# A decoder block's output projection, from four column groups to seven block products

## The chip, the core and the metric

The kernel runs on one core of a Trainium2 chip. A core has five engines that run side by side, each working through its own list of instructions in order: TensorE (PE in the profile; it multiplies matrices), VectorE (DVE), ScalarE (ACT), GpSimd (POOL) and SyncE (SP, which here only issues DMAs). They meet through semaphores: one instruction raises a counter when it ends, another waits until the counter has reached a number. Operands lie in the on-chip memory SBUF, in 128 partitions; TensorE's results go to PSUM, eight banks of 128 x 512 float32. The metric is the device time of one execution in microseconds (us), lower is better.

## The reference

One decoder layer over 512 tokens of width 1024. The input is normalised and projected; a sparse attention mixer and a state-space mixer each give 512 channels; both are projected to 1024 channels, gated and added; one last projection, the residual and a final RMS norm follow. The change is in the last three lines:

```python
branch_a = (o_nsa * silu(gate_nsa)) @ w_proj_nsa          # 512 -> 1024
branch_b = (o_s5 * silu(gate_s5)) @ w_proj_s5             # 512 -> 1024
merged = sigmoid(mg_a) * branch_a + sigmoid(mg_b) * branch_b
x = x + merged @ w_out                                    # 512 tokens, 1024 x 1024
return x * rsqrt(mean(x * x) + eps) * final_g
```

## The kernel before

**Products in three.** Every large matrix product is made in float32 accuracy from three fast products. A float32 operand is split into a high part, which ScalarE or VectorE makes by copying it to the short format fp32r, and a low part, whole minus high, which GpSimd or VectorE makes by a subtraction. `mm3` then runs hi x lo, lo x hi and hi x hi into one PSUM bank; these are the lines L1089, L1090 and L1091, and a bank is full after three matmuls for each 128 rows of the contraction.

**Weights.** They come in blocks of at most 128 x 1024 elements. SP loads a block into one of three buffers `raw`; ScalarE makes its high part (`split_hi`, L787) into one of two buffers `w_hi`; GpSimd makes its low part in four instructions of 128 x 256 (L736) into `w_lo`. Then TensorE may use the block. The order of the blocks is the list of `weight_blocks`, and each engine walks that list.

**The merge stage.** For each dp of 0 to 3, TensorE makes eight banks: B (two channel tiles of `branch_b`), MB (their gate), A and MA (the same for `branch_a`); from dp = 1 on in that order. B and A take 12 matmuls of 128 x 512 each, MB and MA 24. ScalarE takes tanh of each gate bank (L1048). VectorE multiplies it with the B bank (L1908) and the A bank (L1913), adds both (L1502), copies the high part of `merged` to `m_hi` (L1918) and subtracts the low part into `m_lo` (L1919), for channel tile d = 0 to 7.

**The output projection.** Tokens are four tiles of 128. `WA0` to `WA3` are columns 0 to 511 of `w_out`, one bank a token tile, in 96 matmuls of 128 x 512; `W2` is columns 512 to 767 and `W3` columns 768 to 1023, in 96 matmuls of 128 x 256 each. The eight blocks of `w_out` run through the same three `raw` and two `w_hi` buffers as all others.

**The end.** VectorE adds a filled bank to the residual `r_sb` (L1929); ScalarE sums its squares (L1058); VectorE multiplies by the gain `gfin` (L1936). For each of the four `W3` tiles, ScalarE takes the root (L1075), VectorE inverts it in three small instructions, and the halves of the row are scaled by ScalarE (L1079) and VectorE (L1960, L1961) and stored.

No planner is at work: what an engine does is the order in which the program is written.

## Time and profile before

| | us |
|---|---|
| median of three runs (431.71 to 432.31) | 431.74 |
| the profiled execution | 431.85 |
| its span, from the first to the last instruction | 430.0 |
| TensorE busy | 412.2 (96%) |
| VectorE busy | 264.7 (62%) |
| ScalarE busy | 204.2 (47%) |
| GpSimd busy | 202.8 (47%) |

The span is cut into 40 slices of 10.75 us in part 2 of the page; each digit is the busy share of a slice in tenths. TensorE's digits stand at 9 from the third slice to the end. VectorE's fall from 7 to 9 in the attention stage to 1 to 4 from slice 23 on, where the merge stage starts; GpSimd's stay at 5 and 6 there. The part named 4 follows the chain of work that ended last; a line's share there is what it holds of the span, waits included.

### The profile page before, as it was taken

Reading aid. Unit: us, or ns where it says so; the run is one execution under the profiler, and the core shown is the slowest. Engines: PE = TensorE matmul, PEld = TensorE weight load, DVE = VectorE, ACT = ScalarE, POOL = GpSimd, SP = SyncE. Lnnn points to the kernel's source line nnn. Section 1 sums busy time; section 2 is a strip of 40 time slices with the busy share of each in tenths; the row PEclk is TensorE's granted clock in tenths of the full one; section 3 lists DMA queues with packets and bytes.
Section 4 is the critical chain, followed back from the end, with each engine's and each line's share of the span. In section 5 each row is a group of like instructions: output and inputs, shape, how many; then the busy total and the mean of one; then the engine's idle time right before and its main releaser. Section 6 shows DMA issues by size and latency. Waiting matters only on the chain.

```text
span 430.0 us, 7479 instructions
## 1 busy us (share of the span) xinstructions
PE 412.2 (96%) x2768; PEld 339.7 (79%) x2768; DVE 264.7 (62%) x633; ACT 204.2 (47%) x402; POOL 202.8 (47%) x261
## 2 busy tenths in 40 slices
PE   5899999999999999899999999999999999999994
PEld 5788887888778877677787878788788878878994
DVE  2769998799989999998989711321331331331444
ACT  6744587823434667877756532212222222231533
POOL 0364352464269712227152465665665565565630
PEclk9999999999999999999999999999999999999998
DMA  8995992623931455101010127542333333233105
GB/s 286 147 257 163 152 277 71 189 78 98 291 62 40 99 93 156 50 1 24 28 51 2 49 58 273 159 112 88 96 99 96 99 98 99 98 98 99 49 3 194
DMA packets 71747, 48.19 MB, mean 112 GB/s; under 512 B 20368, under 2 KB 67104, under 8 KB 71712
## 3 DMA queue, kind: packets, MB, share of 16 engines
q1 hardware_dynamic: 71408, 47.39, 42.6%
q8 instruction: 22, 0.36, 0.4%
q10 hardware_dynamic: 304, 0.33, 0.2%
q14 instruction: 13, 0.11, 0.1%
HBM read 43.20 MB, written 4.19 MB: 110 GB/s over the span
## 4 chain that ended last, share of the span: by engine, by line
PE 66%; DVE 25%; issue 3%; ACT 3%; POOL 1%; DMA 1%; DVEq 0%; POOLq 0%; ACTq 0%
PE bank L1089 19%; PE bank L1091 18%; PE bank L1090 18%; DVE bank L1502 6%; DVE X L1502 5%; DVE prob L1841 3%; PE bank L1372 3%; PE bank L1393 3%; PE bank L1354 2%; DVE prob L1864 2%; DMA ident<-in_ident 1%; DVE X L1722 1%; DVE probT L1850 1%; PE bank L1385 1%; DVE flat_k L1676 1%
## 5 line engine op out<-in xcount | busy, mean ns | idle before, releaser
L736 POOL TENSOR_TENSOR w_lo<-raw,w_hi 128x256 fp32r<-128x256 f32 (+2 forms) x220 | 165.1, 782 | 141.7 <-ACT w_hi L787 130.6
L1089 PE MATMUL bank<-hT_lo,w_hi 128*128 128x512 f32 x288 | 114.9, 399 | 2.3 <-DVE hT_lo L1542 1.1
L1091 PE MATMUL bank<-hT_hi,w_hi 128*128 128x512 f32 x288 | 112.4, 390 | 0.0
L1090 PE MATMUL bank<-hT_hi,w_lo 128*128 128x512 f32 x288 | 112.2, 390 | 0.0
L787 ACT ACTIVATE w_hi<-raw 128x1024 fp32r<-128x1024 f32 (+2 forms) x56 | 58.5, 1044 | 65.8 <-PE bank L1091 65.0
L1089 PEld LDWEIGHTS bank<-hT_lo,w_hi 128*128 128x128 f32 x288 | 54.0, 188 | 16.0 <-issue 3.0
L1091 PEld LDWEIGHTS bank<-hT_hi,w_hi 128*128 128x128 f32 x288 | 54.1, 188 | 11.6
L1090 PEld LDWEIGHTS bank<-hT_hi,w_lo 128*128 128x128 f32 x288 | 54.1, 188 | 10.3
L999 ACT ACTIVATE prob<-prob,nmax 128x128 f32<-128x128 f32 (+2 forms) x64 | 35.1, 552 | 11.4 <-DVE nmax L1841 11.3
L1048 ACT ACTIVATE tmp<-bank 128x512 f32<-128x512 f32 x16 | 9.5, 597 | 60.0 <-PE bank L1091 57.6
L1913 DVE SCALAR_TENSOR_TENSOR tmp<-tmp,bank 128x512 f32<-128x512 f32 x8 | 5.5, 688 | 49.6 <-ACT tmp L1048 49.6
L1908 DVE SCALAR_TENSOR_TENSOR tmp<-tmp,bank 128x512 f32<-128x512 f32 x8 | 5.5, 688 | 47.3 <-ACT tmp L1048 37.5
L1841 DVE CUSTOM_DVE_ANT_0 prob<-bank,causal 128x128 f32<-128x128 f32 (+2 forms) x64 | 27.2, 485 | 3.0 <-PE bank L1354 2.9
L1864 DVE TENSOR_SCALAR prob<-prob,coef,gate 128x128 f32<-128x128 f32 (+2 forms) x64 | 28.1, 491 | 0.9
L1089 PE MATMUL bank<-w_lo,m_hi 128*128 128x256 f32 (+1 forms) x80 | 26.3, 329 | 1.0 <-POOL f_lo L736 0.6
L1090 PE MATMUL bank<-w_hi,m_lo 128*128 128x256 f32 (+1 forms) x80 | 26.0, 326 | 0.0
L1091 PE MATMUL bank<-w_hi,m_hi 128*128 128x256 f32 (+1 forms) x80 | 26.0, 326 | 0.0
L1372 PE MATMUL bank<-ident,prob 128*128 128x128 f32 x160 | 22.4, 278 | 1.3 <-DVE probT L1850 1.2
L1502 DVE TENSOR_TENSOR bank<-X,bank 128x512 f32<-128x512 f32 (+4 forms) x42 | 22.2, 528 | 1.5
L1372 PEld LDWEIGHTS bank<-ident,prob 128*128 128x128 f32 x160 | 17.7, 140 | 6.1 <-issue 2.8
L1393 PEld LDWEIGHTS bank<-probT,v_tok 128*64 128x64 f32 x288 | 16.4, 137 | 6.8 <-issue 4.1
L1393 PE MATMUL bank<-probT,v_tok 128*64 128x128 f32 (+1 forms) x288 | 20.3, 288 | 0.7 <-DVE probT L1850 0.3
(253 smaller groups left out, 749.1 us busy)
## 6 DMA issues: line engine op xcount, KB each, us to landing
raw<-in_w_in SPq DMA_DIRECT2D x28, 512.0 KB, 3.8
raw<-in_w_in SPq DMA_DIRECT2D x16, 256.0 KB, 3.9
raw<-in_w_out SPq DMA_DIRECT2D x8, 512.0 KB, 3.7
x_sb<-in_x SPq DMA_DIRECT2D x4, 512.0 KB, 5.2
raw<-in_w_proj_s SPq DMA_DIRECT2D x4, 512.0 KB, 3.4
raw<-in_w_proj_nsa SPq DMA_DIRECT2D x8, 256.0 KB, 4.0
r_sb<-in_x SPq DMA_DIRECT2D x1, 2048.0 KB, 8.6
out<-r_sb SPq DMA_DIRECT2D x7, 256.0 KB, 2.3
```

The costliest lines, as they stand in the source:

```text
L736: ins = nc.gpsimd.tensor_tensor(lo[:, ks, cs], whole[:, ks, cs], hi[:, ks, cs].bitcast(F32), ALU.subtract)
L787: nc.scalar.activation(split_views(name)[0], view(raw, k % NRAW, dims), ACT.Copy)\
L999: nc.scalar.activation(pi, pi, ACT.Exp, scale=-1.0, bias=nmax[:, s % 4, g, k:k + 1], accum_out=den[:, s % 4, g, k:k + 1]).then_inc(e_done, 1)
L1048: drain(nc.scalar.activation(tmp[:, 0, :], bk(f"{kind}{d}")[:, :], ACT.Tanh, scale=0.5), f"{kind}{d}")
L1089: nc.tensor.matmul(dst, w[0], x[1], start=first, stop=False, skip_group_check=True)
L1090: nc.tensor.matmul(dst, w[1], x[0], start=False, stop=False, skip_group_check=True)
L1091: return nc.tensor.matmul(dst, w[0], x[0], start=False, stop=last, skip_group_check=True)
L1372: ins = nc.tensor.transpose(bk(job)[:, col:col + P], prob[:, w % 4, g, c + P * kt:c + P * kt + P], ident[:, :])
L1393: ins = nc.tensor.matmul(o[DH * g:DH * g + DH, P * at[0][0]:P * at[0][0] + n], v_tok[:, kt, b, DH * g:DH * g + DH], probT[:, 2 * (w % 2) + ...
L1502: link(V.tensor_tensor(o, x, y, op))
L1841: drain(V.tensor_tensor_reduce(prob[:, s % 4, g, c:c + n], bk(job)[:, c:c + n], causal[:, T - n:T], 1.0, 3.0e38, ADD, ALU.min, nmax[:, s % ...
L1864: V.tensor_scalar(pi, pi, coef[:, s % 4, g, k:k + 1], gate[:, i, HPG * g + r, 1 + b:2 + b], MUL, MUL)\
```

## The change

The output projection is done as a 2 x 2 block product in seven block products instead of eight. `merged` is cut into token halves and channel halves, `w_out` into four blocks of 512 x 512. Each of the products P1 to P7 is 256 tokens x 512 channels x 512 columns: 24 matmuls of 128 x 512, in two token tiles t and two halves of the contraction. Their order is P1, P7, P2, P6, P4, P5, P3. P1, P2 and P3 use a block of `w_out` as it is; P7, P6, P4 and P5 use differences of blocks, made in place by VectorE. Left operands are the quarter blocks of `merged` and sums of them: a difference for d = 0 to 3, and for d = 4 to 7 three sums (`left_sums`).

The second operands are 14 pieces of 128 x 1024, two a product. ScalarE makes the high part of each (`high_part`). The low parts of pieces 3, 5, 7, 9 and 11 are made by VectorE in one instruction of 128 x 1024 (`low_part`), those of the other nine by GpSimd in four of 128 x 256. TensorE waits for the low part of each piece. A product's bank is added to one, two or three places of `r_sb`; P6 accumulates on P1's banks, P4 on P7's and the first tile of P3 on P5's. The last tile of P3 is cut into two halves of 256 columns.

In time, `left_sums(4)` and `left_sums(5)` and the combinations for P6 and P4 stand between VectorE's B and A products of dp = 3, those for P5 and P7 at the end of dp = 2; `left_sums(6)` and `left_sums(7)` stand behind d = 6 and d = 7. Four loads of 1 MB bring the blocks of `w_out` in during dp = 1 and 2, into buffers that are free by then.

```diff
--- before
+++ after
-    b += [(f"wa{n}", 1) for n in range(4)]
-    b += [(f"wo{q}_{h}", 1) for q in (2, 3) for h in range(2)]
+    b += [(f"wo{n}_{h}", 0) for n in ("11", "21", "22") for h in range(2)]
...
+PRODUCTS = ("P1", "P7", "P2", "P6", "P4", "P5", "P3")
...
+PIECE_PLACE = ("oT", "w0", "w1", "h0", "h1", "h2", "h3", "oT", "w0", "w1", "h0", "h1", "h2", "h3")
+PIECE_BEHIND = ("A7", "MA6", "MA7", "MA7", "MA7", "MA7", "MA7", "P1_1", "P1_1", "P7_1", "P7_1", "P2_1", "P2_1", "P6_1")
+LOW_ON_VECTOR = (3, 5, 7, 9, 11)
+LOW_ON_GPSIMD = tuple(p for p in range(14) if p not in LOW_ON_VECTOR)
...
+        COMBINED = ("P5", "P7", "P6", "P4")
...
+                if name in ("mgb2", "pa1", "mga3", "mgb4"):
+                    if name == "mgb2":
+                        sp.wait_ge(f_split, 4)
+                    w_out_block((0, 2, 3, 1)[("mgb2", "pa1", "mga3", "mgb4").index(name)])
...
+            for p in LOW_ON_GPSIMD:
+                (hi, lo), whole = piece_parts(p), piece_whole(p)
+                pl.wait_ge(piece_high, p + 1)
+                for part in range(4):
+                    k, cs = part // 2, slice(256 * (part % 2), 256 * (part % 2) + 256)
+                    ins = nc.gpsimd.tensor_tensor(lo[:, k, cs], whole[:, k, cs], hi[:, k, cs].bitcast(F32), ALU.subtract)
+                ins.then_inc(low_on_gpsimd, 1)
+                if p == 12:
+                    for k in range(4):
+                        pl.wait_ge(s4_high, k + 1)
+                        nc.gpsimd.tensor_tensor(s4_lo[:, k, :], merged_whole[4 + k][:, 0:256], s4_hi[:, k, :].bitcast(F32),
+                                                ALU.subtract).then_inc(s4_split, 1)
...
+            def high_part(p):
+
+                product = PRODUCTS[p // 2]
+                if product in PLAIN:
+                    name = f"wo{PLAIN[product]}_{p % 2}"
+                    ac.wait_ge(raw_full[block_at[name] % NRAW], raw_count[name])
+                else:
+                    ac.wait_ge(t_made, 2 * COMBINED.index(product) + p % 2 + 1)
+                wait_fill(ac, PIECE_BEHIND[p])
+                nc.scalar.activation(piece_parts(p)[0], piece_whole(p), ACT.Copy).then_inc(piece_high, 1)
...
+            for p in range(2, 7):
+                high_part(p)
...
+            for p in range(7, 13):
+                high_part(p)
...
+            ac.wait_ge(root_done, 3)
+            nc.scalar.activation(r_sb[:, 0, low], r_sb[:, 0, low], ACT.Copy, scale=rms[:, 3, 0:1]).then_inc(y_ready[0], 1)
+            root_and_scale(3, 1, 2, low, 1, y_ready[1])
...
+            def piece_products(product, half, t, dst, cols, first, last):
+
+                p = 2 * PRODUCTS.index(product) + half
+                wait_piece_low(pe, p)
+                w = piece_parts(p)
+                for kk in range(2):
+                    ins = mm3(dst, left_side(product, 2 * half + kk, t), [v[:, kk, cols] for v in w],
+                              first and kk == 0, last and kk == 1)
+                return ins
...
+            for product in ("P1", "P7"):
+                pe.wait_ge(m_split, 4)
+                for half in range(2):
+                    for t in range(2):
+                        job = f"{product}_{t}"
+                        if half == 0:
+                            open_bank(pe, job)
+                        ins = piece_products(product, half, t, bk(job)[:, :], every, half == 0, half == 1)
+                        if half == 1:
...
+            for job, cols in (("P3_1a", slice(0, 256)), ("P3_1b", slice(256, 512))):
+                open_bank(pe, job)
+                for half in range(2):
+                    ins = piece_products("P3", half, 1, bk(job)[:, 0:256], cols, half == 0, half == 1)
+                fill(ins, job)
...
+            def left_sums(d):
+
+                k, above, here = d - 4, merged_whole[d - 4], merged_whole[d]
+                s1, s2 = s_whole[:, 0, :], s_whole[:, 1, :]
+                tt(s1, above[:, 256:512], here[:, 256:512], ADD)
+                tt(s2, s1, above[:, 0:256], SUB)
+                split_sum(s_whole[:, :, :].rearrange("p a b -> p (a b)"), f_hi[:, k, :], f_lo[:, k, :]).then_inc(s_split, 1)
+                V.tensor_tensor(here[:, 0:256], here[:, 0:256], s2, SUB).then_inc(s4_made, 1)
+                ve.wait_ge(s_split, k + 1)
+                ve.wait_ge(s4_made, k + 1)
...
+            def right_combination(product):
+
+                n = COMBINED.index(product)
+                left, right, blocks_read = dict(P5=(b12, b11, (0, 2)), P7=(b22, b12, (3,)), P6=(b22, b11, ()), P4=(b21, b22, (1,)))[product]
+                for k in blocks_read:
+                    ve.wait_ge(b_blocks_in[k], 16)
+                if n:
+                    ve.wait_ge(t_made, 2 * n)
+                for h in range(2):
+                    ks = slice(2 * h, 2 * h + 2)
+                    V.tensor_tensor(piece_whole(2 * PRODUCTS.index(product) + h), left[:, ks, :], right[:, ks, :], SUB).then_inc(t_made, 1)
...
+            def low_part(p):
+
+                (hi, lo), whole = piece_parts(p), piece_whole(p)
+                ve.wait_ge(piece_high, p + 1)
+                V.tensor_tensor(lo, whole, hi.bitcast(F32), SUB).then_inc(low_on_vector, 1)
...
+                if dp == 3:
+                    left_sums(4)
+                    left_sums(5)
+                    right_combination("P6")
+                    right_combination("P4")
...
+                    whole = merged_whole[d]
+                    tt(whole, tmp[:, 3, :], tmp[:, 1 + d % 2, :], ADD)
+                    n = 256 if d < 4 else T
+                    ins = split_sum(whole[:, 0:n], m_hi[:, d, 0:n], m_lo[:, d, 0:n])
+                    if d < 4:
+                        ins = left_difference(d)
+                    ins.then_inc(m_split, 1)
                     ve.wait_ge(m_split, d + 1)
...
+                    if d == 6:
+                        left_sums(6)
+                if dp == 2:
+                    right_combination("P5")
+                    right_combination("P7")
...
+            left_sums(7)
+            low_part(3)
+            low_part(5)
+            ve.wait_ge(x_again, 16)
+            ve.wait_ge(gfin_in, 16)
+            for t in range(2):
+                add_product(f"P1_{t}", t, low)
+            low_part(7)
+            for t in range(2):
+                add_product(f"P7_{t}", 2 + t, high)
+            low_part(9)
+            for t in range(2):
+                add_product(f"P2_{t}", t, low, [(f"P1_{t}", 1)])
+            low_part(11)
...
+            add_product("P5_0", 2, high, [("P6_0", 2)])
+            inv = inverse(0, 2, 1, 5)
+            scaled_by_gain(2, high, inv, y_high_ready[2])
+            add_product("P5_1", 3, high, [("P6_1", 2)])
+            add_product("P5_1", 1, high, [("P6_1", 3)])
+            inv = inverse(1, 3, 1, 6)
+            scaled_by_gain(3, high, inv, y_high_ready[3])
+            add_product("P3_0", 0, high, [("P6_0", 3)])
+            add_product("P3_1a", 1, slice(512, 768), [("P5_1", 2)])
+            inv_0 = inverse(2, 0, 1, 7)
+            ve.wait_ge(fin_sq, 8)
+            V.scalar_tensor_tensor(out=fin_part[:, 0, 1:2], in0=ssq4[:, 1, 1:2], scalar=1.0 / D, in1=fin_part[:, 0, 1:2],
+                                   op0=MUL, op1=ADD).then_inc(part_done, 1)
+            ve.wait_ge(part_done, 2)
+            ts(fin_part[:, 1, 1:2], fin_part[:, 0, 1:2], -0.5, None, MUL)
+            add_product("P3_1b", 1, slice(768, 1024), [("P5_1", 2)])
+            scaled_by_gain(0, high, inv_0, y_high_ready[0])
+            inv = inverse(3, 1, 2, 9)
```

The order of the engines at two places, as the two programs issue it. First VectorE from the last B product (B7) of the merge stage. Before (`tmp<-tmp,bank5` and `bank6` are the A products of d = 6 and 7):

```order
L1908 SCALAR_TENSOR_TENSOR tmp<-tmp,bank2 128x512 [waits bank2_filled,bank4_drained]
L1913 SCALAR_TENSOR_TENSOR tmp<-tmp,bank5 128x512 [waits bank5_filled,bank7_drained]
L1502 TENSOR_TENSOR tmp<-tmp 128x512 [waits bank1_drained,bank5_drained]
L1918 CAST m_hi<-tmp 128x512 [waits dve_chain]
L1919 TENSOR_TENSOR m_lo<-tmp,m_hi 128x512 [waits dve_chain]
L1913 SCALAR_TENSOR_TENSOR tmp<-tmp,bank6 128x512 [waits bank6_filled,bank0_drained,merged_split]
L1502 TENSOR_TENSOR tmp<-tmp 128x512 [waits bank2_drained,bank6_drained]
L1918 CAST m_hi<-tmp 128x512 [waits dve_chain]
L1919 TENSOR_TENSOR m_lo<-tmp,m_hi 128x512 [waits dve_chain]
L1929 SCALAR_TENSOR_TENSOR r_sb<-bank1,r_sb 128x512 [waits gfin_in,bank1_filled,x_again,merged_split]
```

Now, from the same B product on (`m_01`, `m_4`, `m_5` are whole rows of `merged`, `s_whole` and `f_hi`, `f_lo` the left sums, `b11` and `b22` blocks of `w_out`):

```order
L2081 SCALAR_TENSOR_TENSOR tmp<-tmp,bank2 128x512 [waits bank2_filled,bank4_drained]
L1635 TENSOR_TENSOR s_whole<-m_01,m_4 128x256
L1635 TENSOR_TENSOR s_whole<-s_whole,m_01 128x256 [waits dve_chain]
L2039 CAST f_hi<-s_whole 128x512 [waits dve_chain]
L2040 TENSOR_TENSOR f_lo<-s_whole,f_hi 128x512 [waits dve_chain]
L2055 TENSOR_TENSOR m_4<-m_4,s_whole 128x256
L1635 TENSOR_TENSOR s_whole<-m_01,m_5 128x256 [waits s4_made,merged_combination_split]
L1635 TENSOR_TENSOR s_whole<-s_whole,m_01 128x256 [waits dve_chain]
L2039 CAST f_hi<-s_whole 128x512 [waits dve_chain]
L2040 TENSOR_TENSOR f_lo<-s_whole,f_hi 128x512 [waits dve_chain]
L2055 TENSOR_TENSOR m_5<-m_5,s_whole 128x256
L2069 TENSOR_TENSOR b22<-b22,b11 128x1024 [waits w_out_combination_made,s4_made,merged_combination_split]
```

Three more block differences stand behind this, then the A product of d = 6 with its four instructions, `left_sums(6)`, the A product of d = 7, and the following rows, the last of VectorE's `left_sums(7)` among them (`hT_lo` is where the low parts of pieces 3 and 5 go):

```order
L1635 TENSOR_TENSOR s_whole<-m_3,tmp 128x256 [waits merged_split]
L1635 TENSOR_TENSOR s_whole<-s_whole,m_3 128x256 [waits dve_chain]
L2039 CAST f_hi<-s_whole 128x512 [waits dve_chain]
L2040 TENSOR_TENSOR f_lo<-s_whole,f_hi 128x512 [waits dve_chain]
L2055 TENSOR_TENSOR tmp<-tmp,s_whole 128x256
L2075 TENSOR_TENSOR hT_lo<-b12,hT_hi 128x1024 [waits piece_high_done,s4_made,merged_combination_split]
L2075 TENSOR_TENSOR hT_lo<-raw,hT_hi 128x1024 [waits piece_high_done]
L2117 SCALAR_TENSOR_TENSOR r_sb<-bank1,r_sb 128x512 [waits bank1_filled,gfin_in,x_again]
L2117 SCALAR_TENSOR_TENSOR r_sb<-bank2,r_sb 128x512 [waits bank2_filled]
L2075 TENSOR_TENSOR oT_lo<-b22,oT_hi 128x1024 [waits piece_high_done]
```

Between the last B product and the first instruction of the projection stage VectorE had eight instructions before; it now has thirty-two, and the low part of piece 3 (the first `hT_lo`) is the thirty-third. Two of the 33 read PSUM (the A products); the other 31 have SBUF operands alone.

Second, TensorE in the projection. Before, between two blocks of WA:

```order
L1089 MATMUL bank4<-w_lo,m_hi 128x512
L1090 MATMUL bank4<-w_hi,m_lo 128x512
L1091 MATMUL bank4<-w_hi,m_hi 128x512
L1089 MATMUL bank1<-w_lo,m_hi 128x512 [waits merged_split,w_lo_done]
L1090 MATMUL bank1<-w_hi,m_lo 128x512
L1091 MATMUL bank1<-w_hi,m_hi 128x512
```

Now, between the two halves of product P7 (banks 3 and 4 are its two token tiles):

```order
L1209 MATMUL bank4<-w_lo,m_hi 128x512
L1210 MATMUL bank4<-w_hi,m_lo 128x512
L1211 MATMUL bank4<-w_hi,m_hi 128x512
L1209 MATMUL bank3<-hT_lo,m_hi 128x512 [waits piece_low_on_vector]
L1210 MATMUL bank3<-hT_hi,m_lo 128x512
L1211 MATMUL bank3<-hT_hi,m_hi 128x512
```

TensorE's second operand there came from GpSimd's list before and comes from VectorE's list now; the matmuls behind it stand in line.

## Rows read from the trace of the kernel before

**Rows 1.** The page: the chain that ended last, shares of the span by engine.

```profile
PE 66%; DVE 25%; issue 3%; ACT 3%; POOL 1%; DMA 1%; DVEq 0%; POOLq 0%; ACTq 0%
```

**Rows 2.** Chain of waits in order of time, the end: start us, us, what.

```profile
377.53 0.50 PE bank L1089
...
424.13 0.43 DVE r_sb L1929
```

**Rows 3.** Timeline of PE: start us, us, engine, line, operation, tiles, shape [idle <-releaser].

```profile
350.12 0.40 PE L1089 MATMUL bank<-hT_lo,w_hi 128*128 128x512 f32 x1
...
391.54 0.39 PE L1090 MATMUL bank<-w_hi,m_lo 128*128 128x512 f32 x1
...
392.90 0.39 PE L1090 MATMUL bank<-w_hi,m_lo 128*128 128x512 f32 x1
...
399.59 0.28 PE L1090 MATMUL bank<-w_hi,m_lo 128*128 128x256 f32 x1
...
400.31 0.28 PE L1090 MATMUL bank<-w_hi,m_lo 128*128 128x256 f32 x1
...
405.72 0.39 PE L1089 MATMUL bank<-w_lo,m_hi 128*128 128x256 f32 x1 [0.34 <-POOL w_lo L736]
...
412.34 0.36 PE L1089 MATMUL bank<-w_lo,m_hi 128*128 128x256 f32 x1 [0.60 <-POOL f_lo L736]
...
423.81 0.28 PE L1091 MATMUL bank<-f_hi,m_hi 128*128 128x256 f32 x1
```

**Rows 4.** Timeline of DVE in the merge stage and behind it.

```profile
361.86 0.69 DVE L1908 SCALAR_TENSOR_TENSOR tmp<-tmp,bank 128x512 f32<-128x512 f32 x1 [4.70 <-ACT tmp L1048]
372.74 0.69 DVE L1913 SCALAR_TENSOR_TENSOR tmp<-tmp,bank 128x512 f32<-128x512 f32 x1 [10.19 <-ACT tmp L1048]
373.46 0.69 DVE L1502 TENSOR_TENSOR tmp<-tmp 128x512 f32<-128x512 f32 x1
```

**Rows 5.** Timeline of POOL: low parts of blocks in the merge and projection stages.

```profile
346.15 3.79 POOL L736 TENSOR_TENSOR w_lo<-raw,w_hi 128x256 fp32r<-128x256 f32 x4 [1.70 <-ACT w_hi L787]
...
362.85 2.83 POOL L736 TENSOR_TENSOR w_lo<-raw,w_hi 128x256 fp32r<-128x256 f32 x4 [2.60 <-ACT w_hi L787]
...
400.87 4.80 POOL L736 TENSOR_TENSOR w_lo<-raw,w_hi 128x256 fp32r<-128x256 f32 x4 [2.61 <-ACT w_hi L787]
```

**Rows 6.** Groups of DVE instructions by line and shape: busy us, mean ns.

```profile
L1919 DVE TENSOR_TENSOR m_lo<-tmp,m_hi 128x512 fp32r<-128x512 f32 x8 | 8.9, 1107 | 0.3
L1918 DVE CAST m_hi<-tmp 128x512 fp32r<-128x512 f32 x8 | 6.8, 847 | 0.3
L1502 DVE TENSOR_TENSOR X<-X,bank 128x256 f32<-128x256 f32 x14 | 5.9, 421 | 0.5
L1901 DVE CAST z_hi<-z 128x512 fp32r<-128x512 f32 x4 | 1.5, 422 | 0.0
L1537 DVE TENSOR_TENSOR w_lo<-raw,w_hi 128x512 fp32r<-128x512 f32 x1 | 0.7, 683 | 0.0
```

**Rows 7.** One line of DVE, L1936: ns min/median/max, first and last start.

```profile
L1936 DVE TENSOR_TENSOR r_sb<-r_sb,gfin x3: 1225/1344/1757, 402.1 to 413.4; 128x1024 f32<-128x1024 f32 x3
```

**Rows 8.** Timeline of ACT and DVE behind the last matmul.

```profile
424.58 0.42 ACT L1058 ACTIVATE qr<-r_sb 128x256 f32<-128x256 f32 x1 [0.56 <-DVE r_sb L1929]
...
426.17 0.72 ACT L1079 ACTIVATE r_sb<-r_sb,rms 128x512 f32<-128x512 f32 x1 [0.75 <-DVE rms L1524]
426.92 0.40 ACTq L1082 DMA_DIRECT2D out<-r_sb  x1
```

**Rows 9.** A stretch behind the last matmul: us, busy of PE PEld DVE ACT POOL, PEclk, DMA, GB/s.

```profile
426.00:427.00 1.00, 0.00 (x0) 0.00 (x0) 0.88 (x3) 0.72 (x1) 0.00 (x0) 0.77 0.26 96
```

**Rows 10.** Timeline of PE at the program's start.

```profile
5.34 4.53 PE L1134 MATMUL bank<-ident 128*128 128x128 f32 x20
9.66 3.01 PE L1139 MATMUL bank<-ident,x_sb 128*128 128x128 f32 x24
```

**Rows 11.** DMA issues on the page: count, KB each, us to landing.

```profile
r_sb<-in_x SPq DMA_DIRECT2D x1, 2048.0 KB, 8.6
```

More of the change, by code:

```diff
@@ new lines, in _ @@
+            low, high = slice(0, 512), slice(512, 1024)
+            for p in range(2, 7):
+                high_part(p)
+            nc.scalar.activation(rms[:, 5, 2:4], ident[:, 0:2], ACT.Sqrt)
+            for p in range(7, 13):
+                high_part(p)
+            for k in range(4):
+                ac.wait_ge(s4_made, k + 1)
+                nc.scalar.activation(s4_hi[:, k, :], merged_whole[4 + k][:, 0:256], ACT.Copy).then_inc(s4_high, 1)
+            for t in range(2):
+                wait_drained(ac, f"P2_{t}")
+                square(t, low, 0)
@@ new lines, in _ @@
+            high_part(13)
+            for t in range(2):
+                wait_drained(ac, f"P4_{t}")
+                square(2 + t, low, 0)
+            for t in range(2):
+                wait_read(ac, f"P5_{t}", 1)
+                square(2 + t, high, 1)
+                root_and_scale(t, 2 + t, 1, low, 2, y_ready[2 + t])
+            wait_drained(ac, "P3_0")
+            square(0, high, 1)
+            ac.wait_ge(fin_sq, 7)
+            nc.scalar.activation(rms[:, 2, 0:1], ssq4[:, 0, 1:2], ACT.Sqrt, scale=1.0 / D, bias=fin_part[:, 0, 0:1]).then_inc(fin_sqrt, 1)
@@ new lines, in _ @@
+            for product in ("P2", "P6", "P4", "P5"):
+                if product == "P2":
+                    pe.wait_ge(m_split, KT)
+                if product == "P6":
+                    pe.wait_ge(s_split, 4)
+                for t in range(2):
+                    job = f"{product}_{t}"
+                    open_bank(pe, job)
+                    for half in range(2):
+                        ins = piece_products(product, half, t, bk(job)[:, :], every, half == 0 and product in ("P2", "P5"), half == 1)
+                    fill(ins, job)
@@ new lines, in _ @@
+            pe.wait_ge(s4_split, 4)
+            open_bank(pe, "P3_0")
+            for half in range(2):
+                ins = piece_products("P3", half, 0, bk("P3_0")[:, :], every, False, half == 1)
+            fill(ins, "P3_0")
+            for job, cols in (("P3_1a", slice(0, 256)), ("P3_1b", slice(256, 512))):
+                open_bank(pe, job)
+                for half in range(2):
+                    ins = piece_products("P3", half, 1, bk(job)[:, 0:256], cols, half == 0, half == 1)
+                fill(ins, job)
@@ new lines, in _ @@
+            times_gain(slice(0, 2), low)
+            for t in range(2):
+                add_product(f"P6_{t}", 2 + t, low)
+                add_product(f"P6_{t}", 2 + t, high, [(f"P7_{t}", 1)])
+                add_product(f"P6_{t}", t, high)
+            for t in range(2):
+                add_product(f"P4_{t}", 2 + t, low, [(f"P6_{t}", 1)])
+            ve.wait_ge(fin_sq, 4)
+            mean_so_far(slice(0, NT), ssq4[:, :, 0])
+            times_gain(slice(2, 4), low)
+            add_product("P5_0", 2, high, [("P6_0", 2)])
```

296 lines of the change are left out of this document (150 added, 146 removed).

## Prediction

> **What bounds the kernel now.** I read the page's chain first: two thirds of what ended last is TensorE, and no other engine comes near it once the attention stage is over [rows 1]. The chain in order of time gives the stage's ends: TensorE begins the output projection at 377.53, and VectorE's last residual, at 424.13, waits for its last matmul [rows 2]. The timeline of TensorE gives the prices: six matmuls of 128 x 512 lie between 391.54 and 392.90, so 0.2267 us each; six of 128 x 256 between 399.59 and 400.31, so 0.12 [rows 3]. The durations of single matmuls (0.39, 0.28) overlap and are no price. The same rows show that TensorE waits only twice in the projection, 0.34 and 0.60 us, for GpSimd's low parts. So this stage is bound by TensorE's number of columns, and what the change takes off is real; the question is what the engines that feed it do with more work.
>
> **What the change takes off.** Before: 96 matmuls of 512 columns and 192 of 256, 21.8 + 23.0 = 44.8 us, and with the waits and the ramps 46.6 from the first start (377.53) to the last end (423.81 + 0.28 = 424.09) [rows 2, 3]. After: 156 of 512 and 24 of 256, 35.4 + 2.9 = 38.2, with the last one's ramp 38.5. **-8.1**, if no operand is late.
>
> **Where an operand is late.** TensorE's second half of P7 needs the low part of piece 3, and this is the 33rd instruction in VectorE's list behind the product B7. TensorE would be there after 36 matmuls: 377.53 + 36 x 0.2267 = 385.7. P2 to P3 stand behind it in TensorE's list, so every microsecond that piece 3 is late moves the end.
>
> VectorE's list by rows of instructions that ran without GpSimd beside them [rows 6, 7]: a TENSOR_TENSOR of 256 columns 0.42, a CAST of 512 0.42, a TENSOR_TENSOR of 512 0.68, one of 1024 1.225 (the least of its three). A `left_sums` is 3 x 0.42 + 0.42 + 0.68 = 2.37, four of them 9.5; four block differences 4.9; the chains of d = 6 and 7 are 0.69 [rows 4] + 0.68 + 0.42 + 0.68 = 2.5 each; piece 3's low part 1.2. Sum 20.6, and 33 gaps of 0.03 (372.74 + 0.69 to 373.46 [rows 4]) 1.0. B7's product starts at 361.86 and takes 0.69 [rows 4]. It comes about 1.2 later now: GpSimd's low part for MB6 ended at 346.15 + 3.79 = 349.94, 0.2 before TensorE took it at 350.12 [rows 3, 5], and one of the block differences for P5 and P7 (1.225 each) now holds up its last instruction by about 1.0, the others that for MB7 by some 0.2. So VectorE alone would finish piece 3 at 361.86 + 0.69 + 1.2 + 20.6 + 1.0 = 385.3, just in time.
>
> But GpSimd is not idle there. The same CAST takes 0.847 while GpSimd makes low parts, against 0.422 without; the same TENSOR_TENSOR 1.107 against 0.683; the one of 1024 columns 1.757 against 1.225 [rows 6, 7]. The addition is 0.43, 0.42 and 0.53, whatever the length, and GpSimd's four instructions take 3.79 and 4.80 in place of 2.83 [rows 5]: the two engines take turns, instruction by instruction. Of the 33, 31 have only SBUF operands, as all of these have; the two that read PSUM I leave at 0.69. GpSimd has work all along, 32 instructions of the blocks mga6 and mga7 and of pieces 0, 1, 2, 4, 6 and 8, but for a gap of some 1.3 us before mga7, in which about 4 of the 31 run free. 27 x 0.425 = 11.5: piece 3 is done at 385.3 + 11.5 = 396.8, **+11.1** on TensorE's 385.7. Shorter waits for GpSimd's pieces 1 and 2 (GpSimd is slowed likewise, 0.9 to 1.7 for an instruction instead of 0.71) lie inside these 11.1, as TensorE would meet the wait for piece 3 anyway.
>
> No row shows an instruction of 256 columns beside GpSimd, and 12 of the 31 are such. If the price grew with length (0.42 x 1.107 / 0.683), each would lose 0.26 and the sum would fall by 12 x 0.165 = 2.0; if VectorE found gaps in GpSimd's list throughout, it would fall by the whole 11.5. I take the constant price, which two lengths in the rows show. The Trainium skill (SBUF — State Buffer, Who interferes with whom) says that the later of the two blocks for the whole of the other's instruction, and that two SBUF inputs are enough for it; by that the small instructions pay the full turn and the sum stands, by a split of bandwidth it would be the 2.0 lower.
>
> **The clock.** Of the 11.1 TensorE loses some 4 earlier and waits about 7 in one piece. Behind its last matmul, idle since 424.09, the granted clock is 0.77 in the stretch 426 to 427 and so has begun to fall to its lower level [rows 3, 9]. The wait for piece 3 is a longer idle than that, so the projection would resume at 1.2 GHz. No row shows how long this lasts in mid-program. At the start 20 transposes took 4.53 us where 24 like them took 3.01 behind [rows 10]: 2.0 us lost, though the granted clock is recorded as full there. Bounds 0 and 2.0; I take the middle, **+1.0**, since that record speaks against the upper end. The Trainium skill (TensorE: Matmul & The Clock Gate, Why this matters for your kernels) asks for no long idle between bursts of matmuls, since the clock then returns to half; by that there is a price at all, and zero is the less likely end.
>
> **The end.** Before, the last DMA is issued 2.83 us after the last matmul (426.92 - 424.09) [rows 3, 8]. Now ScalarE scales tile 0 (0.72) ahead of the last root: +0.7. And VectorE falls behind TensorE from P5 on: from the add of P5_0 to that of P3_1b it has four adds of 0.69 and one of 0.42, two gain scalings of 512 columns (0.75 each, estimated from neighbours of 0.69), and three inversions that each wait for a square, a root and 0.75 of small instructions (about 1.6, 1.6 and 0.9 [rows 8]), with the small ones of the mean 9.2 us, where TensorE needs 24 x 0.2267 + 24 x 0.12 = 8.3. It also starts some 0.6 late, behind the squares of P4. Together **+2.2**; bounds 0.7 (VectorE keeps pace) and 3.0.
>
> **At no cost.** Four loads of 1 MB join SP's queue; 2 MB landed in 8.6 us [rows 11], so a block behind one of them comes some 4 us later, and blocks are loaded two blocks, some 10 us, ahead. If that cover went, a block would be a few us late once. ScalarE's 14 high parts and four small ones stand in a stage in which it mostly waits. The extra differences for d = 0 to 3 lengthen VectorE's chain by less than the 10 us that it waits for each product [rows 4].
>
> **Sum.** 431.85 - 8.1 + 11.1 + 1.0 + 2.2 = 438.05 against the profiled execution, which is 0.1 above the median: **437.9**, 1.4% slower.
>
> **Rivals.**
> 1. The price per turn grows with length, or more of VectorE's list runs free: 2.0 to 4 us less wait, 434 to 436. For it: the unknown above. Against: the two lengths that are shown.
> 2. Faster: VectorE gets its turns mostly in GpSimd's gaps, piece 3 comes with at most 3 us of delay in all and the clock stays up. Then the 1.2 of the merge stage and about 1.1 for GpSimd's pieces 1 and 2 are left: 431.85 - 8.1 + 2.3 + 2.2 = 428.3, and 426 without the lag at the end. For it: alone, VectorE is done at 385.3. It decides if piece 3 is in by 390.7 (8.1 - 2.2 - 0.9 = 5.0 behind 385.7), that is, with at most 12 of the 31 instructions held up. Against: GpSimd has 32 instructions waiting in that time.
> 3. The same mechanism at half strength: piece 3 at about 391.5, 431 to 432.7, no change that can be told.
> 4. More than forecast: after the half-rate stretch or through pieces 5 and 7, which VectorE makes next, TensorE waits again, 440 to 442. Against: pieces 5 and 7 have 2.6 us and more between need and need.
>
> **Chances.** Forecast 0.48, rival 1 0.15, rival 4 0.07: slower 0.70. Rival 3: 0.06. Rival 2: 0.24. A measurement of this kernel tells about 0.2% (0.9 us) from no change. Range 428.3 to 440.5; it leaves out rival 2's lower part and most of rival 4. The likeliest case's own range is 435 to 440.
>
> **What would show it.** In the profile after: one wait of TensorE of 6 to 8 us between the halves of P7, put down to VectorE; L2069 and the 256-column instructions near 1.7 and 0.85 us each; a stretch of 1.2 GHz behind that wait; no wait of over 0.5 us from P2 on; and 4.5 to 6 us from the last matmul to the last DMA issue in place of 2.83. The forecast is wrong if TensorE runs through P7 with waits of less than 4 us, or if the wait there is put down to GpSimd or ScalarE.

## The result, and the profile after

The changed kernel takes 438.76 us (median of 4 runs, 438.7 to 438.8) against 431.85 for the kernel before in the same comparison (4 runs, 431.71 to 432.31): a ratio of 1.0158, 95% interval 1.014 to 1.0176. It is slower, by 1.6%; 437.9 us was predicted. The profiled execution took 438.78 us with a span of 436.6; before it was 431.85 with 430.0. One execution of the fifth experiment below, of 817.65 us, was disturbed; the median there is that of its other three (434.98 counts the disturbed one in), and its timelines come from one more execution of the same kernel.

The page after, part 1 (busy us, share of the span, instructions):

```profile
PE 408.6 (94%) x2660; PEld 331.1 (76%) x2660; DVE 313.0 (72%) x684; ACT 210.2 (48%) x406; POOL 219.7 (50%) x269
```

TensorE is busy for 3.6 us less, VectorE for 48 us more. What TensorE waits for in the projection, from the view of waits (us in total, times, longest):

```profile
PE bank L1209 <- DVE hT_lo L2075: 6.4, 1, 6.4
PE bank L1209 <- POOL w_lo L847: 1.8, 2, 1.0
```

Before, there were two short waits for GpSimd [rows 3]. There are two such now as well (1.8 us in all), and a new one of 6.4 us for a low part that VectorE makes. The timeline of TensorE after (start us, us, ..., idle before and its releaser in brackets) shows where:

```profile
379.09 0.47 PE L1209 MATMUL bank<-oT_lo,m_hi 128*128 128x512 f32 x1
...
383.04 0.50 PE L1209 MATMUL bank<-w_lo,m_hi 128*128 128x512 f32 x1 [0.95 <-POOL w_lo L847]
...
386.91 0.47 PE L1209 MATMUL bank<-w_lo,m_hi 128*128 128x512 f32 x1 [0.85 <-POOL w_lo L847]
...
396.34 0.80 PE L1209 MATMUL bank<-hT_lo,m_hi 128*128 128x512 f32 x1 [6.42 <-DVE hT_lo L2075]
...
397.36 0.63 PE L1211 MATMUL bank<-hT_hi,m_hi 128*128 128x512 f32 x1
397.79 0.63 PE L1209 MATMUL bank<-hT_lo,m_hi 128*128 128x512 f32 x1
...
401.14 0.40 PE L1211 MATMUL bank<-hT_hi,m_hi 128*128 128x512 f32 x1
401.38 0.40 PE L1209 MATMUL bank<-hT_lo,m_hi 128*128 128x512 f32 x1
...
428.65 0.28 PE L1211 MATMUL bank<-hT_hi,oT_hi 128*128 128x256 f32 x1
```

The projection starts at 379.09, 1.56 later than before [rows 2]. Each half of P1 and P7 is 12 matmuls, 2.72 us; the rest of the distance between these starts is what TensorE lost: 1.23 at 383.04, 1.15 at 386.91, 6.71 at 396.34. From there the starts are 0.43 apart until 401.14 and 0.23 behind it. The granted clock in the same stretch (us, busy of PE, PEclk, DMA, GB/s):

```profile
393.00:394.00 1.00, 0.00 (x0) 1.00 0.61 236
394.00:395.00 1.00, 0.00 (x0) 0.62 0.01 2
395.00:396.00 1.00, 0.00 (x0) 0.50 0.00 0
...
400.00:401.00 1.00, 1.00 (x4) 0.50 0.06 16
401.00:402.00 1.00, 1.00 (x5) 0.97 0.00 0
```

The clock falls to half (1.2 GHz) during the wait, and stays there for 4.7 us of work behind it. From 396.34 to the last end at 428.93 TensorE took 32.59 us; 120 x 0.2267 + 24 x 0.12 + 0.16 for the last one's ramp is 30.24. The lower clock cost 2.35, if the prices of before [rows 3] hold here; the 105 matmuls that start between 402.07 and 425.89 are 0.2269 apart, so they do.

VectorE's list behind B7 (timeline, as above), which answers to [rows 4, 6, 7]:

```profile
362.55 0.69 DVE L2081 SCALAR_TENSOR_TENSOR tmp<-tmp,bank 128x512 f32<-128x512 f32 x1 [5.06 <-ACT tmp L1142]
363.15 0.42 DVE L1635 TENSOR_TENSOR s_whole<-m 128x256 f32<-128x256 f32 x1
363.60 0.95 DVE L1635 TENSOR_TENSOR s_whole<-s_whole,m 128x256 f32<-128x256 f32 x1
...
371.03 6.62 DVE L2069 TENSOR_TENSOR b<-b 128x1024 f32<-128x1024 f32 x4
377.57 0.68 DVE L2091 SCALAR_TENSOR_TENSOR tmp<-tmp,bank 128x512 f32<-128x512 f32 x1
...
386.99 1.02 DVE L1635 TENSOR_TENSOR tmp<-tmp 128x512 f32<-128x512 f32 x1
388.04 0.85 DVE L2039 CAST m_hi<-tmp 128x512 fp32r<-128x512 f32 x1
...
390.08 0.83 DVE L1635 TENSOR_TENSOR s_whole<-m,tmp 128x256 f32<-128x256 f32 x1
...
394.71 1.57 DVE L2075 TENSOR_TENSOR hT_lo<-b,hT_hi 128x1024 fp32r<-128x1024 f32 x1
```

Behind B7's row at 362.55 no row until 396.28 has an idle in brackets: VectorE is never without work, and nearly every instruction is 0.33 to 0.54 longer than its like that runs alone, most of them 0.41 to 0.44. Of the 31 with SBUF operands alone, four show the short time.

The end, from the timelines of VectorE, ScalarE and its DMA queue; it answers to [rows 8]:

```profile
430.24 0.42 DVE L2117 SCALAR_TENSOR_TENSOR r_sb<-bank,r_sb 128x256 f32<-128x256 f32 x1
...
431.12 0.70 ACT L1199 ACTIVATE r_sb<-r_sb,rms 128x512 f32<-128x512 f32 x1
...
433.50 0.41 ACTq L1202 DMA_DIRECT2D out<-r_sb  x1
```

The last residual starts 1.31 behind the last matmul's end (before: 0.04), and the last DMA is issued 4.57 behind it (before: 2.83). So 1.27 of the 1.74 that the end grew by is VectorE's lag; 0.47 comes behind that add, where the last root now waits for the scaling of 0.70.

### The profile page after: what moved, and what is told of

Read it like the earlier page. It is cut to its first block and busy times, and to the rows that moved or that the text cites. A ratio compares the mean times of both kernels' runs of the same rounds, so it can differ in the third digit from the quotient of the medians.

```text
span 436.6 us, 7364 instructions
## 1 busy us (share of the span) xinstructions
PE 408.6 (94%) x2660; PEld 331.1 (76%) x2660; DVE 313.0 (72%) x684; ACT 210.2 (48%) x406; POOL 219.7 (50%) x269
## 5 line engine op out<-in xcount | busy, mean ns | idle before, releaser
L806 POOL TENSOR_TENSOR w_lo<-raw,w_hi 128x256 fp32r<-128x256 f32 (+2 forms) x192 | 146.3, 793 | 124.4 <-ACT w_hi L868 113.2
L868 ACT ACTIVATE w_hi<-raw 128x1024 fp32r<-128x1024 f32 (+2 forms) x49 | 51.0, 1042 | 47.1 <-PE bank L1211 46.4
L1635 DVE TENSOR_TENSOR X<-X,bank 128x256 f32<-128x256 f32 (+7 forms) x47 | 19.6, 417 | 1.6
L1983 DVE COPY probT<-bank 128x384 f32<-128x384 f32 (+1 forms) x24 | 14.3, 597 | 4.2 <-PE bank L1492 4.2
L2117 DVE SCALAR_TENSOR_TENSOR r_sb<-bank,r_sb 128x512 f32<-128x512 f32 (+1 forms) x20 | 12.4, 655 | 3.6 <-PE bank L1211 3.6
```

Of the source, the lines that this page charges most:

```text
L806: ins = nc.gpsimd.tensor_tensor(lo[:, ks, cs], whole[:, ks, cs], hi[:, ks, cs].bitcast(F32), ALU.subtract)
L868: nc.scalar.activation(split_views(name)[0], view(raw, k % NRAW, dims), ACT.Copy)\
L1635: link(V.tensor_tensor(o, x, y, op))
L2117: drain(V.scalar_tensor_tensor(out=r, in0=bk(job)[:, 0:cols.stop - cols.start], scalar=0.125, in1=r, op0=MUL, op1=ADD), job)
```

## The experiments

The theory: GpSimd and VectorE take turns, instruction by instruction, so VectorE's list behind B7 takes 33.7 us and piece 3 is late. The rivals: the list is late by its length, start or order alone; GpSimd or ScalarE is what TensorE waits for; the lower clock has another cause. The medians of the kernel before were 431.81 to 431.86 in all comparisons.

**1. GpSimd held back.** Does GpSimd's work beside it make VectorE late?

```diff
                 pl.wait_ge(piece_high, p + 1)
+                if p == 4:
+                    pl.wait_ge(low_on_vector, 1)
```

> GpSimd's low parts of pieces 4, 6 and 8 wait until VectorE has made that of piece 3; nothing is left out. Theory (the two engines take turns, so VectorE's list is late because GpSimd works beside it): from 386.8 on VectorE runs alone, its nine instructions from d = 7's sum to piece 3's low part take 5.65 us (0.69, 0.42, 0.68, 0.42, 0.42, 0.42, 0.68, 0.42, 1.225 and eight gaps of 0.03) in place of 9.29 (386.99 to 396.28). Piece 3 is done at 392.65, TensorE's wait at P7 falls from 6.42 to about 2.8 us, and its clock does not fall. GpSimd's piece 4 is then late by about 1 us at P2. Time about 433.7 us. Rival (the list is late by its own length and start, the turns cost little): piece 3 still at about 396, pieces 4 and 6 late behind it, 439 to 442 us.

Measured: 436.76 us (ratio 1.0113, 1.0096 to 1.013). VectorE's timeline, the same instructions as above from 386.99 on:

```profile
387.51 0.69 DVE L1637 TENSOR_TENSOR tmp<-tmp 128x512 f32<-128x512 f32 x1
388.24 0.43 DVE L2041 CAST m_hi<-tmp 128x512 fp32r<-128x512 f32 x1
...
389.43 0.42 DVE L1637 TENSOR_TENSOR s_whole<-m,tmp 128x256 f32<-128x256 f32 x1
...
391.92 1.23 DVE L2077 TENSOR_TENSOR hT_lo<-b,hT_hi 128x1024 fp32r<-128x1024 f32 x1
```

and TensorE's:

```profile
393.21 0.50 PE L1211 MATMUL bank<-hT_lo,m_hi 128*128 128x512 f32 x1 [2.81 <-DVE hT_lo L2077]
...
398.09 0.65 PE L1211 MATMUL bank<-hT_lo,m_hi 128*128 128x512 f32 x1 [1.87 <-POOL hT_lo L849]
```

The same nine instructions take 387.51 to 393.15, 5.64 us, where 5.65 was expected and 9.29 were needed beside GpSimd. So the turns are shown to cost 3.65 us in this stretch alone, and the wait falls to the 2.81 expected. The time missed by 3.1: GpSimd's piece 4, made late beside VectorE's pieces 5 and 7 (4.64 us), held TensorE for 1.87 instead of 1; behind this second wait the clock did fall (0.61 in 398 to 399, 0.50 until 401), which I had not counted on and which cost 1.7 us (27.52 needed from 398.09 on, 29.23 taken); and the merge stage ended 0.5 later in this execution (the projection starts at 379.60, not 379.09).

**2. The wait filled.** Does the idle itself lower the clock?

```diff
+                    if (product, half) == ("P7", 1):
+                        open_bank(pe, "P2_0")
+                        for _ in range(28):
+                            nc.tensor.matmul(bk("P2_0")[:, :], left_side("P7", 0, 0)[0], piece_parts(2)[0][:, 0, every],
+                                             start=True, stop=True, skip_group_check=True)
```

> 28 matmuls of 128 x 512 into a bank that is free, 6.35 us at full clock, stand between the halves of P7, where TensorE waits 6.42 us; their result is overwritten by P2. Theory (the idle itself lowers the clock, and the lower clock then costs 2.35 us: 32.59 us from the resumption at 396.34 to the last end at 428.93, against 120 x 0.2267 + 24 x 0.12 + 0.16 = 30.24): granted clock 1.00 from 390 to 401, the first eleven matmuls of the second half about 0.23 apart in place of 0.43, time 438.8 - 2.35 = 436.4. Rival (the lower clock comes from elsewhere, or the matmuls' weight loads and reads hold up VectorE): 438.8 or more.

Measured: 437.03 us (1.0121, 1.0106 to 1.0136). TensorE's timeline and its granted clock:

```profile
396.81 0.50 PE L1209 MATMUL bank<-hT_lo,m_hi 128*128 128x512 f32 x1 [0.20 <-DVE hT_lo L2080]
```

```profile
396.00:397.00 1.00, 0.80 (x4) 1.00 0.00 0
```

The clock stays at 1.00, and from the resumption to the last end (427.19) TensorE needs 30.38 us in place of 32.59: 2.21 us were the clock's. The gain in time is 0.5 less, as everything from the merge stage on stood some 0.4 later in this execution (386.91 in after is 387.29 here). Work that computes nothing made the kernel 1.7 us faster. The Trainium skill (TensorE: Matmul & The Clock Gate, Why this matters for your kernels) advises against idle stretches between matmuls for this reason, and the two traces agree.

**3. The order by need, for piece 3 alone.** VectorE makes piece 3's low part ahead of `left_sums(6)`.

```diff
                     if d == 6:
+                        low_part(3)
                         left_sums(6)
...
             left_sums(7)
-            low_part(3)
             low_part(5)
```

> Only piece 3's low part moves: VectorE makes it behind the split of d = 6, ahead of left_sums(6), where it stood behind left_sums(7). Theory (one list that is too long, so the wait moves to the next operand that it makes): no wait at P7; piece 5 comes 1.6 us later than piece 3 did, at 398.0, and TensorE, which wants it at 389.9 + 2.72 + 1.36 = 394.0, waits 4.0 us there; the clock, which fell 4.7 us after TensorE went idle, stays up or falls just at the end. Last matmul at 398.0 + 26.2 = 424.2: about 434.0 us (436 if the clock falls). Rival (piece 3 alone was late, the rest of the list has time): the wait goes whole, 438.8 - 6.4 - 2.35 = 430.

Measured: 435.93 us (1.0094, 1.0079 to 1.0109). TensorE's timeline and clock:

```profile
384.00 0.50 PE L1209 MATMUL bank<-w_lo,m_hi 128*128 128x512 f32 x1 [1.78 <-POOL w_lo L847]
...
398.25 0.50 PE L1209 MATMUL bank<-hT_lo,m_hi 128*128 128x512 f32 x1 [3.31 <-DVE hT_lo L2075]
```

```profile
398.00:399.00 1.00, 0.75 (x3) 1.00 0.00 0
399.00:400.00 1.00, 1.00 (x5) 0.85 0.07 16
400.00:401.00 1.00, 1.00 (x3) 0.50 0.00 0
...
403.00:404.00 1.00, 1.00 (x5) 0.94 0.00 0
```

The wait has moved from piece 3 to piece 5, which comes at 398.25 (398.0 expected): the rival, that piece 3 alone was late, is out. The clock fell here too, but only after TensorE had resumed: by the shares in PEclk it was at half from 399.7 to 403.1, and TensorE lost 1.7 us. So the upper figure (436) applied. The wait at 384.00 is 0.8 longer than in the change: GpSimd's block for piece 1 takes 4.88 us in place of 4.09, as the long low part of piece 3 now stands beside it. (Two readings in the expectations are off. In the change the clock fell 4.3 us after TensorE went idle, at 394.2, not 4.7. And the 3.9 us in a later expectation was read from whole microseconds; 3.4 is right.)

**4. The block differences early, four at a time.** They go into dp = 1 and 2, where VectorE waits for 5 to 10 us.

```diff
+                if dp == 2:
+                    right_combination("P6")
+                    right_combination("P4")
                 if dp == 3:
                     left_sums(4)
                     left_sums(5)
-                    right_combination("P6")
-                    right_combination("P4")
...
-                if dp == 2:
+                if dp == 1:
                     right_combination("P5")
                     right_combination("P7")
```

> The eight block differences (right_combination) move into stretches in which VectorE waits: those for P5 and P7 to the end of dp = 1, those for P6 and P4 between the B and A products of dp = 2. Same work. Theory (VectorE's list between B7 and piece 3 is too long once each instruction pays its turn with GpSimd): the 6.6 us of four differences leave that list; A6 runs as soon as ScalarE's tanh is there, at about 372.9 in place of 377.57, and piece 3 is done 18.7 us behind that, at 391.6. TensorE, which no longer waits for late B and A banks (about 1.2), is there at 388.7 and waits 2.9 us, its clock does not fall; last matmul at 391.6 + 30.24 = 421.8, 7.1 us earlier than 428.93: about 431.7 us. Rival (the differences collide with GpSimd in dp = 1 and 2 too and hold up B and A banks there): two thirds of it at most, 434 to 436 us.

Measured: 439.17 us (1.0174, 1.0151 to 1.0197), no better than the change itself; both forecasts fell, and the rival's mechanism was the right one, stronger than it said. GpSimd's and TensorE's timelines (the profiled execution took 440.77 us, the longest of four, 438.29 to 440.77):

```profile
331.90 9.20 POOL L806 TENSOR_TENSOR w_lo<-raw,w_hi 128x256 fp32r<-128x256 f32 x8 [4.66 <-ACT w_hi L868]
```

```profile
324.51 0.50 PE L1209 MATMUL bank<-hT_lo,w_hi 128*128 128x512 f32 x1 [1.76 <-POOL w_lo L806]
338.40 0.50 PE L1209 MATMUL bank<-hT_lo,w_hi 128*128 128x512 f32 x1 [2.72 <-POOL w_lo L806]
...
397.62 0.80 PE L1209 MATMUL bank<-hT_lo,m_hi 128*128 128x512 f32 x1 [4.64 <-DVE hT_lo L2075]
```

VectorE was free there, but its partner in the turns was not: GpSimd needs 9.20 us for two blocks that take 5.6 alone, TensorE waits for them twice, and the clock falls behind the second wait (0.50 from 339 to 342). The wait for piece 3 is 1.8 us shorter and paid for twice over.

**5. The differences early, a pair at a time.** Behind d = 3, B4, B5 and B6.

```diff
+                    if d in (4, 5, 6):
+                        right_combination(("P7", "P6", "P4")[d - 4])
...
-                if dp == 2:
+                if dp == 1:
                     right_combination("P5")
-                    right_combination("P7")
```

> The four pairs of block differences go one pair at a time into VectorE's waits: P5's behind d = 3, P7's behind B4, P6's behind B5, P4's behind B6. Same work. Theory (each of VectorE's long instructions holds up one of GpSimd's; four in a row, as in the run with all eight early, made GpSimd's block 3.1 us longer, 8.72 against 5.6 for two blocks, while it had 2.2 to 2.6 us of idle before a block): two in a row fit, no TensorE wait of over 0.5 us in dp = 2 and 3, A6 at about 372.9, piece 3 18.7 us behind that at 391.6, TensorE there at 388.5, a wait of 3.1 us, and a stretch of lower clock behind it that costs 1.7 (3.9 us of it followed a wait of 3.3). Last matmul ends at 423.5, 5.4 earlier than 428.93: about 433.3 us. Rival (any difference in those stages costs TensorE what it saves later): 437 us or more.

Measured: 434.70 us (1.0065, 1.0049 to 1.0082). The same kernel was run and profiled once more:

> The spread differences alone, unchanged, for a readable profile: its time was 434.98 where 433.3 was expected. By the theory either the wait at P7 is 1.5 us longer than 3.1, with GpSimd beside VectorE for longer, or the lower clock costs more than 1.7. One time near 435 us.

It took 434.46. GpSimd's timeline, two of its four blocks beside a pair, and TensorE's:

```profile
323.93 4.49 POOL L806 TENSOR_TENSOR w_lo<-raw,w_hi 128x256 fp32r<-128x256 f32 x4 [1.92 <-ACT w_hi L868]
...
358.09 4.54 POOL L806 TENSOR_TENSOR w_lo<-raw,w_hi 128x256 fp32r<-128x256 f32 x4 [3.04 <-ACT w_hi L868]
```

```profile
328.51 0.47 PE L1209 MATMUL bank<-oT_lo,w_hi 128*128 128x512 f32 x1 [0.72 <-issue]
...
362.73 0.47 PE L1209 MATMUL bank<-oT_lo,w_hi 128*128 128x512 f32 x1 [0.86 <-issue]
...
392.23 0.79 PE L1209 MATMUL bank<-hT_lo,m_hi 128*128 128x512 f32 x1 [4.63 <-DVE hT_lo L2075]
```

A pair adds up to 1.7 us to a block (4.49 and 4.54 against 2.82 alone). Two of the four pairs cost TensorE nothing; the other two do. The trace gives the waits of 0.72 and 0.86 to issue, but each ends 0.1 us behind the end of GpSimd's block (328.42 and 362.63), so these are waits for GpSimd, and the forecast that none over 0.5 would be left in dp = 2 and 3 fell there. The same instructions as in the fourth run, at most one stage later, are 4.5 us faster: how many stand beside one of GpSimd's blocks is what differs. The forecast was 1.4 us low. In the profiled execution (1.2 above the forecast) piece 3 came 0.6 later than expected, with A6 at 374.73 and not 372.9, TensorE was there 1.1 earlier than expected, and the lower clock behind the wait of 4.63 that both made, not 3.1, cost 2.1 instead of 1.7.

**6. VectorE's order by need, and both edits together.**

```diff
                     if d == 6:
                         left_sums(6)
+                        low_part(3)
...
-            left_sums(7)
-            low_part(3)
             low_part(5)
...
                 add_product(f"P1_{t}", t, low)
+            left_sums(7)
             low_part(7)
```

> Only VectorE's order behind A6 changes, to the order in which TensorE needs things: left_sums(6), piece 3's low part, A7 and the split of d = 7, piece 5's low part, the two P1 adds, then left_sums(7) and piece 7. Theory (same list, same turns; the waits are what comes late at its place): piece 3 at 387.9, no wait at P7; d = 7 at 392.3 and piece 5 at 394.0, just in time for P2; left_sums(7) at 400.1, which P6 wants at 398.05: a wait of 2 to 2.5 us at P6, with 0 to 1.5 for the clock. Last matmul at 422.6 to 424.1: 432.4 to 433.9 us. Rival (the length of the list decides, not its order): the sum of waits stays near 6, 437 to 439 us.

> Both edits together. Theory: A6 at 372.9, left_sums(6) done at 381.6, piece 3 at 383.2 (needed at 387.5), d = 7 at 387.0 (390.2), piece 5 at 388.7 (391.6), left_sums(7) at 394.8 (395.7), piece 7 at 396.4 (397.0): TensorE waits nowhere over 1 us behind the merge stage, the granted clock stays at 1.00, projection from 378.4 in 38.5 + 0.6 + the gap of 0.5, last matmul at 418.0. With the 9.85 us that stood between last matmul's end and the whole time (438.78 - 428.93): 427.9 us, faster than before. Rival (GpSimd's low parts become the bound once VectorE is early, as it pays the same turns): waits of 2 to 4 us for GpSimd in the projection, 430 to 433 us.

Measured: the order alone 433.42 us (1.0037, 1.0022 to 1.0051); with the pairs 429.17 us (0.9945, 0.9927 to 0.9963; 5 runs, four of them 429.05 to 429.18, one 431.20), faster than the kernel before. With the order alone, the trace shows one wait for VectorE in the projection, 0.91 for piece 7 (another of 0.48, given to issue, ends 0.1 behind VectorE's add of P5_0, on whose bank TensorE goes on with P3); `left_sums(7)`, for which 2 to 2.5 were expected, was just in time (its low part ends at 398.04, P6 starts at 398.09):

```profile
400.65 0.50 PE L1209 MATMUL bank<-oT_lo,f_hi 128*128 128x512 f32 x1 [0.91 <-DVE oT_lo L2075]
```

With both, the projection starts at 379.19 and has one wait, for GpSimd:

```profile
385.17 0.47 PE L1209 MATMUL bank<-w_lo,m_hi 128*128 128x512 f32 x1 [0.38 <-POOL w_lo L847]
```

Behind 386 the granted clock stays at 1.00, and the last matmul ends at 418.21 (418.0 expected): the rival, that GpSimd becomes the bound, is out. VectorE's work is the same as in the change, and most of it still pays its turn (19 of the 29 instructions with SBUF operands alone from B7 to piece 7's low part); it stands where TensorE hardly waits for it. Of the 1.3 us that the forecast missed, 1.1 are the end: the last scaling ends 5.66 behind the last matmul in place of 4.57 (5.87 with the order alone), because VectorE lags behind a TensorE that no longer waits.

**7. The end.** The last half tile's add ahead of tile 0's inversion, once in the change itself and once with both edits, there with the gain product of tiles 2 and 3 behind the add of P5_0 as well.

```diff
-            inv_0 = inverse(2, 0, 1, 7)
+            add_product("P3_1b", 1, slice(768, 1024), [("P5_1", 2)])
...
-            add_product("P3_1b", 1, slice(768, 1024), [("P5_1", 2)])
+            inv_0 = inverse(2, 0, 1, 7)
```

> Only the end of VectorE's list changes: the add of the last half tile (P3_1b) stands ahead of the inversion for tile 0 in place of behind it. Theory (the end is VectorE's own lag: the add started at 430.24, 1.31 us behind the last matmul's end): the add starts at 429.0, tile 0's inversion is done at 430.5 in place of 429.83 and delays ScalarE's scaling of tile 0; the last scalings start at 432.3 in place of 432.75, 438.76 - 0.45 = 438.3 us. Rival (ScalarE sets the end, with two squares, two roots and two scalings behind the last matmul): no change, 438.6 to 438.9 us.

> The run with both order edits (429.17 us), and two moves in VectorE's last list: the P3_1b add ahead of tile 0's inversion, as in the run on the end (it gave 438.76 - 438.14 = 0.62), and the gain product of tiles 2 and 3 (1.72 us at 409.70, ahead of the P5_0 add at 411.34, while the square that follows that add leaves VectorE idle for 0.79) behind that add. Theory (behind the last matmul VectorE's own lag, 5.66 us from 418.21 to the last scaling's end at 423.87, is the bound now that TensorE does not wait): P5_0's add starts at 409.70 in place of 411.34, the gain product covers the 0.79 of idle, so some 0.8 of it is won, and 0.6 from the other move: 427.8 us. Rival (ScalarE's squares and roots are the bound there): 0.6 at most, 428.6 or more.

Measured: 438.14 us (1.0146, 1.0131 to 1.0161) and 428.08 us (0.9915, 0.9901 to 0.9928; 5 runs, 428.04 to 428.29). VectorE's timeline in the latter, whose last matmul ends at 418.32:

```profile
410.10 0.69 DVE L2117 SCALAR_TENSOR_TENSOR r_sb<-bank,r_sb 128x512 f32<-128x512 f32 x1 [0.33 <-PE bank L1211]
...
418.35 0.42 DVE L2117 SCALAR_TENSOR_TENSOR r_sb<-bank,r_sb 128x256 f32<-128x256 f32 x1 [0.42 <-PE bank L1211]
...
422.05 0.75 DVE L2144 SCALAR_TENSOR_TENSOR r_sb<-r_sb,rms,gfin 128x512 f32<-128x512 f32 x1
```

The last scaling ends 4.48 behind the last matmul in place of 5.66, and the last add now waits for TensorE. VectorE's lag is part of the end, then: with both edits, reordering its list paid 1.1 us, where 1.4 were expected. In the change itself the median is 0.6 lower, where 0.45 was expected, but that is within the 0.9 us that the prediction allows for a measurement; its profile shows the end shorter by 0.27 (4.30 behind the last matmul in place of 4.57), so the rival is not out there. This version is 3.7 us, 0.85%, faster than the kernel before.

## Why the prediction came out as it did, step by step

- **-8.1, TensorE's columns: as forecast.** From 379.09 to 428.93 are 49.84 us; less 9.09 lost in the three waits and 2.35 to the clock, 38.40 remain (38.5 forecast, 46.56 before). The 9.09 and the 2.35 were found with the same prices, so this alone is no test; the run with both edits of the sixth experiment is one: its projection takes 39.01 (379.19 to 418.21) with 0.53 lost at its one wait, so 38.48.
- **+11.1, piece 3: as forecast in place, cause and size.** TensorE resumed at 396.34, 10.6 behind the 385.7 at which it would have been there; piece 3 was expected at 396.8. Of that, 1.56 is the late start, 1.23 and 1.15 the waits for pieces 1 and 2, 6.71 the wait at P7. B7 stands 0.7 later than before, not 1.2, but the delay itself is as forecast, for the stage ahead of it stands earlier: GpSimd's block at 346.15 before [rows 5] is here at

```profile
345.58 4.77 POOL L806 TENSOR_TENSOR w_lo<-raw,w_hi 128x256 fp32r<-128x256 f32 x4 [1.69 <-ACT w_hi L868]
```

  That is 0.57 earlier, so from there to B7 1.26 were lost. Some 0.4 of the 0.57 was gained in dp = 0 and 1, where GpSimd's blocks beside VectorE take 3.52 in place of 3.74 (at 307.35, and 307.72 before); the prediction had no such term. The count of 27 instructions that pay out of 31 is what the trace has, and its instructions of 256 columns that pay took 0.83 to 0.96 in place of 0.42, so the price is the constant one and rival 1's (0.68) is out. That they pay a turn that doesn't shrink with their length is what the Trainium skill (SBUF — State Buffer, Who interferes with whom) leads one to expect; the trace agrees in that. The price is smaller, though, than the 0.71 that one of GpSimd's instructions takes alone (2.83 for four [rows 5]), so a wait for the whole of the other's instruction is not what the rows show. The first experiment took the turns away in the last nine instructions and their 3.65 us went with them; for the other instructions the durations are the evidence.
- **+1.0, the clock: missed, and outside its bounds of 0 and 2.0.** The lower clock cost 2.35 (2.21 by the run that kept it up). The step that failed is the reading of the program's start [rows 10], from which the bound came. The view of windows shows a clock of 1.00 there, and I took the middle of the bounds because of it; but the trace's list of clock levels begins only at 10.12 us, and 1.00 is what the view prints where the list has no entry. The rate of the transposes (the number in brackets, in a stretch ahead of that entry and one behind it) tells more:

```profile
6.00:7.00 1.00, 1.00 (x7) 1.00 1.02 418
11.00:12.00 1.00, 1.00 (x12) 1.00 0.83 203
```

  The first 23 start 0.213 apart, those behind 10.2 us 0.109, so the lower level held there until 10.1 and cost 2.4, more than the 2.0 that I read from the first 20. In the rows of after the granted clock is 0.50 from the resumption until 401.1, 4.7 us of work with starts 0.43 apart in place of 0.227. Mechanism right, size off by 1.35. That 2.4 and 2.35 are so close is not shown to be more than chance; other stretches in these runs cost 1.7 and 2.1.
- **+2.2, the end: 1.74 (4.57 against 2.83).** VectorE's lag added 1.27 (1.5 forecast), ScalarE's extra scaling 0.47 and not its whole 0.70.
- **At no cost: so it was.** TensorE waits for no DMA; the differences for d = 0 to 3 hold up nothing. The signs named for the profile after are all in it.

The sum by these: -8.16 + 10.65 + 2.35 + 1.74 = 6.58, the 6.6 by which the span grew; 0.33 more lies outside the span (2.18 against 1.85). The small misses of the second and the fourth step (-0.45 and -0.46) took back most of the clock's +1.35. That the total came out closer than its steps is luck. The time of the second rival (428.3, VectorE in GpSimd's gaps) was reached in the end, but in another way: about two thirds of the instructions still pay their turn, in places where TensorE hardly waits for them.

## What to carry to other kernels

Count a list's instructions, not only their time: on VectorE each with two SBUF operands, and here the CAST too, paid 0.33 to 0.54 us while GpSimd had work, whatever its length, and the same price shows on the other side when the list is moved beside GpSimd's. Before a change is called too much work, put the list in the order in which its results are needed: here the order and the placement were worth 9.6 us with not one instruction less. And where TensorE must wait in mid-program, add the half-rate stretch behind the wait to the price.
